# Splitting each weight in two halves, in consecutive score steps, in the attention cycles of a two-layer trunk

### Which function is being tuned?

```python
for l in range(DEPTH):                       # 2 layers
    h = rms_norm(x, norm_g[l])
    proj = jnp.einsum('btd,dc->btc', h, w_in[l])          # all projections
    q_a, kv_a, g_a, z_a, q_b, k_b, v_b, f_b, z_b, merge = jnp.split(proj, split_at, axis=-1)
    y_a = nsa_mixer(q_a, kv_a, g_a, ...) * jax.nn.silu(z_a)        # compressed, selected, window
    y_b = fox_mixer(q_b, k_b, v_b, f_b, b_forget[l]) * jax.nn.silu(z_b)   # causal, forget gates
    r_a, r_b = jnp.split(merge, 2, axis=-1)
    merged = (jax.nn.sigmoid(r_a) * jnp.einsum('btc,cd->btd', y_a, w_proj_nsa[l])
              + jax.nn.sigmoid(r_b) * jnp.einsum('btc,cd->btd', y_b, w_proj_fox[l]))
    x = x + jnp.einsum('btd,de->bte', merged, w_out[l])
return rms_norm(x, final_g)
```

### Which lines change?

In the attention cycles `split_hi` and `split_lo` give way to versions that take four of the eight chunks. ScalarE's halves stand in the step in which the unit begins and in the next; VectorE's in that next step and the one after. `w_hi_done` and `w_lo_done` are raised with the second half only. Outside the cycles the splits stay whole.

```diff
+            def split_hi_half(half, par, part):
+
+                chunks = slice(KT // 2 * part, KT // 2 * part + KT // 2)
+                if part == 0:
+                    act.wait_ge(w_landed[par], 16 * (half + 1))
+                    act.wait_ge(unit_mm, 2 * half + par - 1)
+                ins = act.activation(w_hi[:, par, chunks, :], w_raw[:, par, chunks, :], ACT.Copy)
+                if part == 1:
+                    ins.then_inc(w_hi_done, 1)
...
                 for slot, units in plan.begin.items():
                     for u in units:
-                        at(slot, lambda u=u: split_hi(*cycle.unit(u + 1)))
+                        at(slot, lambda u=u: split_hi_half(*cycle.unit(u + 1), 0))
+                        at(slot + 1, lambda u=u: split_hi_half(*cycle.unit(u + 1), 1))
...
+            def split_lo_half(half, par, part):
+
+                chunks = slice(KT // 2 * part, KT // 2 * part + KT // 2)
+                dve.wait_ge(w_hi_done, 2 * half + par + 1)
+                ins = dve.tensor_tensor(w_lo[:, par, chunks, :], w_raw[:, par, chunks, :], w_hi[:, par, chunks, :],
+                                        ALU.subtract)
+                if part == 1:
+                    ins.then_inc(w_lo_done, 1)
...
                 for slot, units in plan.begin.items():
                     for u in units:
-                        at(slot + 1, lambda u=u: split_lo(*cycle.unit(u + 1)))
+                        at(slot + 1, lambda u=u: split_lo_half(*cycle.unit(u + 1), 0))
+                        at(slot + 2, lambda u=u: split_lo_half(*cycle.unit(u + 1), 1))
```

### Where does the old version spend its time?

The page is one execution under the profiler, slowest core; times in us unless marked ns, Lnnn a source line. Parts: engine busy times, 40 slices in busy tenths (PEclk is TensorE's granted clock), DMA queues, the critical chain, the costliest instruction groups (busy, mean ns, idle before and its releaser), DMA issues.

```text
span 1497.0 us, 24977 instructions
## 1 busy us (share of the span) xinstructions
PE 1473.5 (98%) x7677; PEld 1241.3 (83%) x7677; DVE 1029.9 (69%) x2461; ACT 907.5 (61%) x1891; POOL 486.3 (32%) x578
## 2 busy tenths in 40 slices
PE   7999999999999999999999999999999999999998
PEld 6788888888888888888887888888888888888887
DVE  4877788788788874434567788788788787643444
ACT  5677767777777762222446777777777776422233
POOL 1425445445445320000014445455455363000000
PEclk9999999999999999999999999999999999999999
DMA  9222222222212143333372222212122221433332
GB/s 249 73 71 58 57 57 57 57 58 57 55 47 62 49 127 98 86 106 88 99 191 74 57 58 57 54 48 62 50 57 56 56 57 46 147 89 104 92 99 85
DMA packets 221827, 117.86 MB, mean 79 GB/s; under 512 B 17560, under 2 KB 220336, under 8 KB 221232
## 3 DMA queue, kind: packets, MB, share of 16 engines
q1 hardware_dynamic: 219440, 107.13, 27.1%
q0 software_dynamic: 1728, 8.66, 1.5%
q10 hardware_dynamic: 576, 1.06, 0.2%
HBM read 110.41 MB, written 6.42 MB: 78 GB/s over the span
## 4 chain that ended last, share of the span: by engine, by line
PE 87%; DVE 5%; ACT 4%; issue 2%; POOL 1%; SPq 1%; DMA 1%; ACTq 0%; DVEq 0%; POOLq 0%
PE acc L1635 61%; PE o_pair L1713 7%; PE turned L1695 7%; PE scores L1687 4%; PE scores L1686 4%; ACT w_hi L720 1%; DVE w_lo L1093 1%; PE misc L1724 1%; PE acc L1896 1%; ACT q_swap L750 1%; DMA w_raw<-in_w_in_dram 1%; DVE yt_lo L1479 1%; PE misc L1658 1%; PE o_pair L1739 0%; PE misc L1732 0%
## 5 line engine op out<-in xcount | busy, mean ns | idle before, releaser
L1635 PE MATMUL acc<-u_hi,w_hi 128*128 128x512 f32 x1120 | 444.6, 397 | 10.4 <-DVE w_lo L1093 4.4
L1635 PE MATMUL acc<-u_hi,w_lo 128*128 128x512 f32 x1120 | 442.6, 395 | 0.0
L1635 PE MATMUL acc<-u_lo,w_hi 128*128 128x512 f32 x1120 | 442.5, 395 | 0.0
L836 ACT ACTIVATE prob<-prob,row_max 128x128 f32<-128x128 f32 (+3 forms) x384 | 215.2, 560 | 181.9 <-DVE row_max L1259 179.9
L1093 DVE TENSOR_TENSOR w_lo<-w_raw,w_hi 128x1024 fp32r<-128x1024 f32 x188 | 233.8, 1244 | 89.2 <-ACT w_hi L720 87.5
L647 POOL TENSOR_SCALAR prob<-prob,row_inv,gates 128x128 f32<-128x128 f32 (+3 forms) x256 | 170.6, 666 | 331.1 <-DVE row_inv L1266 329.6
L720 ACT ACTIVATE w_hi<-w_raw 128x1024 fp32r<-128x1024 f32 x188 | 198.0, 1053 | 103.2 <-PE acc L1635 90.2
L1635 PEld LDWEIGHTS acc<-u_hi,w_hi 128*128 128x128 f32 x1120 | 211.4, 189 | 53.9 <-issue 6.1
L1635 PEld LDWEIGHTS acc<-u_hi,w_lo 128*128 128x128 f32 x1120 | 211.2, 189 | 39.7
L1635 PEld LDWEIGHTS acc<-u_lo,w_hi 128*128 128x128 f32 x1120 | 211.4, 189 | 38.0
L1259 DVE CUSTOM_DVE_ANT_0 prob<-scores,causal 128x128 f32<-128x128 f32 (+3 forms) x384 | 184.8, 481 | 44.5 <-PE scores L1687 34.1
(11 more groups left out here) (223 smaller groups left out, 2247.0 us busy)
## 6 DMA issues: line engine op xcount, KB each, us to landing
w_raw<-in_w_in_dram SPq DMA_DIRECT2D x140, 512.0 KB, 3.9
w_raw<-in_w_proj_nsa_dram SPq DMA_DIRECT2D x16, 512.0 KB, 3.9
w_raw<-in_w_proj_fox_dram SPq DMA_DIRECT2D x16, 512.0 KB, 4.0
w_raw<-in_w_out_dram SPq DMA_DIRECT2D x16, 512.0 KB, 4.1
x_scratch<-xT POOLq DMA_DIRECT2D x2, 2048.0 KB, 7.8
xT<-x_scratch POOLq DMA_DIRECT2D x2, 2048.0 KB, 8.5
x_nat<-in_x_dram SPq DMA_DIRECT2D x4, 512.0 KB, 6.8
c_w<-in_cmp_w_k_dram SPq DMA_DIRECT2D x4, 512.0 KB, 6.1
```

Of the source, the lines that this page charges most:

```text
L836: act.activation(prob[:, ring, 0:width], prob[:, ring, 0:width], ACT.Exp, bias=row_max[:, ring:ring + 1], scale=-1.0, accum_out=row_sum[:, ...
L1635: ins = pe.matmul(acc[par][0:width, :], w[:, par, k, 0:width], rhs, start=(n == 0), stop=(n == 23))
```

### How fast was the old version?

| what | value |
|---|---|
| median of three runs | 1497.9 us (1497.68 to 1498.43) |
| the profiled execution, its own time | 1498.7 us |
| its span in the profile | 1497.0 us |
| TensorE busy | 1473.5 us, 98% |
| VectorE busy | 1029.9 us, 69% |
| ScalarE busy | 907.5 us, 61% |
| GpSimd busy | 486.3 us, 32% |
| mean granted TensorE clock | 0.997 |

### What was expected?

The prediction took TensorE to bound the attention cycles. Stalls of 1.1 plus 0.3 us over 16 cycles, 16 x 1.4 = 22 us, added to 1497.9 gave about 1520; it predicted 1519 us, range 1503 to 1538.

### Did it help?

New time over old: 1.0586, so slower.

| what | before | after |
|---|---|---|
| median | 1497.9 us (1497.36 to 1499.9) | 1585.3 us (1584.62 to 1586.68), five runs each |
| ratio | | 1.0586, 95% interval 1.0574 to 1.0597 |
| span of the profiled execution | 1497.0 us | 1583.6 us |
| TensorE busy | 1473.5 us, 98% | 1494.9 us, 94% |
| one attention cycle (second layer) | 57.36 us | 63.13 us |

The change costs 87 us. The last two rows already tell that it is not work: each of the two engines that got more instructions is busy for well under 1 us more in a cycle that became 5.8 us longer.

A forecast was written before the change was run, and what follows sets the result against it.

The forecast's parts named there:

- TensorE bounds the cycles, so only a new stall matters.: Attention cycles: TensorE waits only twice, 2.5 us in 500 us, so shortening other engines' work gains almost nothing.
- The first half-subtraction waits for ScalarE's second half.: VectorE, step after the split began: its first half now waits behind ScalarE's exponential, PSUM copy and second half.
- What follows on VectorE is 1.4 us later.: VectorE's half-subtraction ends at 1056.6, where the whole one ended at 1055.26; what follows is about 1.4 us later.
- Other halves and overheads fall into idle time.: VectorE's other half and the overheads, estimated at 0.14 us per split on ScalarE, fall into later idle.
- TensorE stalls 1.1 us a cycle at this weight and 0.3 at the next, 1.4 in all.: Transposes behind the forgetting query's rounding: 0.3 us slack, so 1.1 us stall; next unit, with key rounding, may add 0.3.
- The other side: Rival: idle time read as bound to ScalarE absorbs the delay, maxima come earlier; stays at 1498 us (within 0.2%: chance 0.15).

### Why was the prediction right about the wait and wrong in its size?

The main cause: in the changed kernel VectorE's first half-subtraction waits for a semaphore that ScalarE raises only with its second half, and that half is work of the same step, behind an exponential and a copy. VectorE idles there for 1.7 us in the mean of a cycle's six weights (10.4 us a cycle, 0.8 before), its next step is late, and TensorE, which from 870 to 1230 us of the kernel before was busy without a gap, waits at the transposes of the probabilities. With a semaphore of its own for the first half, and all halves where the change put them, the kernel took 1496.29 us (0.9986 of before); with no halving but the same wait it took 1646.09.

Point by point:

- *TensorE bounds the cycles, so only a new stall matters.* Right. With all halves kept and the wait gone, the kernel took 0.14% less than before (interval 0.04 to 0.23%).
- *The first half-subtraction waits for ScalarE's second half.* Right: with this wait alone removed, the time was that of before.
- *What follows on VectorE is 1.4 us later.* Too small: 1.9 us at the one weight that was followed, the one ahead of the forgetting query's rounding. From the start of the four transposes to the end of the half-subtraction the forecast had 2.5 us (1054.12 to 1056.6); the trace has 3.0 (1119.15 to 1122.18). The forecast let ScalarE's copy start as soon as its transposes ended. But ScalarE was late itself: its exponentials wait for VectorE's maxima, 18.8 us a cycle instead of 11.7, and it reached the copy at 1120.35, 1.2 us after the transposes' start, where 0.6 was assumed. The delay goes round: VectorE late, maximum late, exponential late, second half late, VectorE waits longer.
- *Other halves and overheads fall into idle time.* Right in the total: with VectorE alone in halves the kernel took 1496.82 us, ratio 0.9995, and with both engines in halves and the wait gone 1496.29. A half-subtraction of 512 elements lasts 0.69 us and a whole one of 1024 lasts 1.23; from start to start, with the overlap of neighbours, it is 0.61 and 1.14, so two halves cost VectorE under 0.1 us more than a whole. The page "VectorE: DVE Perf Modes" of the Trainium skill (section "Side-by-side: where the cycles go for N=2048 bf16") gives an operation a fixed part of some 150 cycles at 0.96 GHz besides one element a cycle in the plain mode. By that page, as an estimate, 512 and 1024 elements take about 0.7 and 1.2 us, and the trace agrees with 0.69 and 1.23. One half is an exception: the second half of the followed weight lasts 1.54 us (from 1124.68), while GpSimd's product of 1.28 us (from 1124.39) runs. What lengthens it is not shown; it is not the loss, since with the wait gone it lasts 1.56 us and the time is that of before.
- *TensorE stalls 1.1 us a cycle at this weight and 0.3 at the next, 1.4 in all.* This is the step that failed: it counted two of six weights and two of eight places, and put the others at nothing. At the two places that were forecast, the groups of four transposes behind the rounding of the query and of the key, the trace has 0.74 and 0.46 us: 1.2 against 1.4. That the sums are close is in part luck: 0.74 stands for 1.1 and 0.46 for 0.3, and the delay behind the first was 1.9 us and not 1.4, while TensorE had already lost 0.42 us of it at a pair of transposes before. The other 4.7 us of a cycle's 5.88 lie elsewhere: 3.8 at the pairs of transposes, 2.6 to 4.0 us after the ends of the waits, and 0.9 at one group of three. Sorted by the weight whose wait stands last before each place, the two weights that were counted lost 1.16 and 0.57 us, and the other four 0.64, 1.39, nothing and 2.12, or 4.15 us for which the forecast had no term. These transposes wait for the inverse and its scaling, and also for VectorE to empty the PSUM bank that they write, which the forecast left out. In the kernel before, that subtraction ended 1.1 us ahead of its transposes at the weight that was followed, but only 0.14 us ahead at the weight behind which VectorE takes out the shared query (1020.33 against 1020.47), which is the distance at which the stalled transposes follow it after the change: no slack at all. All six weights carry the same wait; one was followed, and one was given 0.3 us without a working.

So 16 x 1.4 = 22 us was forecast and 87 came. *The other side*, that idle time would absorb the delay, was not borne out: idle time absorbed the overheads and not the wait.

The page "Perfetto Trace Analysis" of the Trainium skill (section "Optimization Strategy") advises to take the gaps of the engine that limits and find the semaphore that each waits for. In the trace after, that leads from the transposes to VectorE's subtraction and on to its 10.4 us of waits, as the runs bear out. Before the change that engine had no gaps there: from 870 to 1230 us it was busy for 360.0 of 360 us. What would have given the size is the time by which each transposes' inputs came early, for all six weights.

### What carries over to other kernels?

When work is cut in parts and spread over steps, cut its semaphore too: a consumer that waits for the last part, in the step in which that part is made, turns a pipeline between two in-order engines into a hand-over inside one step. Busy shares do not show how much delay a schedule bears; here VectorE at 80% and ScalarE at 75% of the cycles could not take 1.7 us of wait per weight. To size such a delay, list the slack at every place where the limiting engine consumes, over the whole period, and take into account that the producer of the wait is delayed in turn.

### What did the runs show of the hardware?

Some stretches with long stalls were followed by a lower clock, and others were not. In the kernel that has the same-step wait and no halving (1646.09 us), TensorE was busy for 2.27 of the 4 us from 1056 to 1060 us, and in the next 4 us it was granted 0.57 of full speed, so most of that stretch at 1.2 instead of 2.4 GHz; then it was 1.00 again. But from 1124 to 1128 us TensorE was busy for 2.27 of 4 us too, and was granted 1.00 there and in the next 4 us; what makes the difference is not shown. Ten of its stretches of 40 us between 200 and 1360 us show 0.96 instead of 1.00, so, as an estimate, some 10 x 0.04 x 40 = 16 us of clock; the kernel before has one such stretch there (800 to 840 us). The changed kernel, with shorter stalls, kept 1.00 from 930 to 1310 us and has 0.96 in one stretch, from 840 to 880 us.

The rows of the 1646.09 us kernel from 1056 to 1064 us, with their columns (the granted clock stands third from the end):

```profile
core 0: us, PE busy (x) PEld busy (x) DVE busy (x) ACT busy (x) POOL busy (x), PEclk, DMA share, GB/s
1056.00:1060.00 4.00, 2.27 (x12) 1.57 (x11) 3.90 (x12) 2.11 (x5) 1.23 (x2) 1.00 0.51 131
1060.00:1064.00 4.00, 4.00 (x18) 3.66 (x17) 1.68 (x8) 3.48 (x10) 2.22 (x3) 0.57 0.00 0
```
